# Moving small operations between VectorE, GpSimd and ScalarE, and one more stage in the output LayerNorm pipeline

### Which function is being tuned?

```python
h = x @ w_in + b_in                      # q | k | v | z (2x1024) | gate_a | gate_g
y_a = sliding_window_attention(q, k, v, sinks) @ w_branch_attn
y_g = (u * (tril(W_s) @ layer_norm(v_gelu) + b_s)) @ w_branch_gmlp   # u, v_gelu = split(gelu(z))
x = layer_norm(alpha * x + (sigmoid(gate_a) * y_a + sigmoid(gate_g) * y_g) @ w_out)
x = layer_norm(alpha * x + square(relu(x @ w_up)) @ w_down)
# attention, window 128, blocks of 128 queries against 256 keys, 16 query heads on 4 key heads:
m = maximum(max(scores), sink)
p = exp(scores - m)
out = (p / (sum(p) + exp(sink - m))) @ v
```

### What does the change do?

The scalar steps of `ln_stats` after the aggregation (variance plus epsilon, the power, minus mean times the result) all go to GpSimd, in four operations where there were three on two engines. In attention the difference of the sink and the maximum goes to GpSimd, the reciprocal becomes a power of -1 on GpSimd and is emitted with its addition ahead of the unit's other work (`att_C1a`), and the copy of the transposed attention block goes from ScalarE to VectorE. In the output stage the normalization (`o_B1`) and the affine part (`o_B`) become separate stages, one step apart; the buffers of that stage are fixed ones in place of the rotating ones, and the first up products come one step later. `ln_normalize` and `ln_affine` are the two halves of the old `ln_apply`, which the second LayerNorm still calls.

```diff
@@ -244,6 +244,7 @@
         ones_bf = sb("ones_bf", [128, 128], BF16)
         Cg = sb("Cg", [128, 8, 128], F32)
         mhalf = sb("mhalf", [128, 1])
+        cm1 = sb("cm1", [128, 4])
         amask = sb("amask_s", [128, 512], BF16)
         amask0 = sb("amask0_s", [128, 512], BF16)
         identb = sb("identb", [128, 128], BF16)
@@ -339,6 +340,7 @@
         P.op("dve", lambda e: e.memset(ones_bf[:], 1.0), writes=[B_c["ones_bf"]])
         P.op("dve", lambda e: e.memset(epsc[:], EPS), writes=[B_c["eps"]])
         P.op("dve", lambda e: e.memset(mhalf[:], -0.5), writes=[B_c["mhalf"]])
+        P.op("dve", lambda e: e.memset(cm1[:], -1.0), writes=[B_c["mhalf"]])
         s2, bs2 = nscr()
         ld("sp", s2[0:1, :], bzv_d[:, :], [bs2])
         s3, bs3 = nscr()
@@ -451,13 +453,25 @@
             P.op("dve", lambda e: e.bn_stats(out=stt[:, 0:6], in_=src_ap[:, 0:512]), reads=[src_buf], writes=[bst])
             P.op("dve", lambda e: e.bn_stats(out=stt[:, 6:12], in_=src_ap[:, 512:1024]), reads=[src_buf], writes=[bst])
             P.op("dve", lambda e: e.bn_aggr(out=stt[:, 12:14], in_=stt[:, 0:12]), reads=[bst], writes=[bst])
-            P.op("dve", lambda e: e.tensor_scalar(out=stt[:, 14:15], in0=stt[:, 13:14], scalar1=EPS, scalar2=None, op0=ALU.add),
-                 reads=[bst], writes=[bst])
+            P.op("pool", lambda e: e.tensor_tensor(out=stt[:, 14:15], in0=stt[:, 13:14], in1=epsc[:, 0:1], op=ALU.add),
+                 reads=[bst, B_c["eps"]], writes=[bst])
             P.op("pool", lambda e: e.tensor_tensor(out=stt[:, 15:16], in0=stt[:, 14:15], in1=mhalf[:, 0:1], op=ALU.pow),
                  reads=[bst, B_c["mhalf"]], writes=[bst])
-            P.op("dve", lambda e: e.scalar_tensor_tensor(out=stt[:, 16:17], in0=stt[:, 12:13], scalar=-1.0, in1=stt[:, 15:16],
-                                                         op0=ALU.mult, op1=ALU.mult), reads=[bst], writes=[bst])
+            P.op("pool", lambda e: e.tensor_tensor(out=stt[:, 17:18], in0=stt[:, 12:13], in1=cm1[:, 0:1], op=ALU.mult),
+                 reads=[bst, B_c["mhalf"]], writes=[bst])
+            P.op("pool", lambda e: e.tensor_tensor(out=stt[:, 16:17], in0=stt[:, 17:18], in1=stt[:, 15:16], op=ALU.mult),
+                 reads=[bst], writes=[bst])
             return stt, bst
+
+        def ln_normalize(src_ap, src_buf, stt, bst):
+            P.op("act", lambda e: e.activation(out=src_ap, in_=src_ap, func=AF.Identity, bias=stt[:, 16:17], scale=stt[:, 15:16]),
+                 reads=[src_buf, bst], writes=[src_buf])
+
+        def ln_affine(src_ap, src_buf, gamma_ap, beta_ap, dst_ap, dst_bufs):
+            P.op(ENG_LN_G, lambda e: e.tensor_tensor(out=src_ap, in0=src_ap, in1=gamma_ap, op=ALU.mult),
+                 reads=[src_buf, B_ln], writes=[src_buf])
+            P.op(ENG_LN_B, lambda e: e.tensor_tensor(out=dst_ap, in0=src_ap, in1=beta_ap, op=ALU.add),
+                 reads=[src_buf, B_ln], writes=dst_bufs)
 
         def ln_apply(src_ap, src_buf, stt, bst, gamma_ap, beta_ap, dst_ap, dst_bufs):
             P.op("act", lambda e: e.activation(out=src_ap, in_=src_ap, func=AF.Identity, bias=stt[:, 16:17], scale=stt[:, 15:16]),
@@ -608,8 +622,8 @@
                 bpts = Buf("pts")
                 P.op("act", lambda e: e.activation(out=praw16[:, 0:1024], in_=Sall, func=AF.Exp, bias=stt[:, 1:2], scale=0.125),
                      reads=[B_ps[b2], B_ps[b2 + 1], bst], writes=[bpraw])
-                P.op("dve", lambda e: e.tensor_scalar(out=stt[:, 8:12], in0=negsink[:, hk * 4:hk * 4 + 4], scalar1=stt[:, 1:2], scalar2=None,
-                                                      op0=ALU.subtract),
+                P.op("pool", lambda e: e.tensor_tensor(out=stt[:, 8:12], in0=negsink[:, hk * 4:hk * 4 + 4], in1=stt[:, 1:2].broadcast_to([128, 4]),
+                                                       op=ALU.subtract),
                      reads=[bst, B_c["negsink"]], writes=[bstB])
                 P.op("act", lambda e: e.activation(out=stt[:, 12:16], in_=stt[:, 8:12], func=AF.Exp, scale=-1.0), reads=[bstB], writes=[bstB])
                 c.update(bstB=bstB, bstC=bstC, bpts=bpts)
@@ -657,16 +671,22 @@
                 mm_group(fo, [bpraw, c["bpts"], B_V], [B_ps[bo]])
                 c.update(bo=bo, Ov=Ov)
 
+            def att_C1a(u):
+                c = ctx[u]
+                stt, bo, Ov = c["stt"], c["bo"], c["Ov"]
+                bstB, bstC = c["bstB"], c["bstC"]
+                P.op("dve", lambda e: e.tensor_tensor(out=stt[:, 16:20], in0=Ov[:, :, 64:65].rearrange("p j o -> p (j o)"),
+                                                      in1=stt[:, 12:16], op=ALU.add),
+                     reads=[B_ps[bo], bstB], writes=[bstC])
+                P.op("pool", lambda e: e.tensor_tensor(out=stt[:, 20:24], in0=stt[:, 16:20], in1=cm1[:, 0:4], op=ALU.pow),
+                     reads=[bstC, B_c["mhalf"]], writes=[bstC])
+
             def att_C(u):
                 blk, hk = units[u]
                 c = ctx[u]
                 stt, bst, bo, Ov = c["stt"], c["bst"], c["bo"], c["Ov"]
                 ablk16, bablk = ablk_of[blk]
                 bstB, bstC = c["bstB"], c["bstC"]
-                P.op("dve", lambda e: e.tensor_tensor(out=stt[:, 16:20], in0=Ov[:, :, 64:65].rearrange("p j o -> p (j o)"),
-                                                      in1=stt[:, 12:16], op=ALU.add),
-                     reads=[B_ps[bo], bstB], writes=[bstC])
-                P.op("dve", lambda e: e.reciprocal(out=stt[:, 20:24], in_=stt[:, 16:20]), reads=[bstC], writes=[bstC])
                 P.op("dve", lambda e: e.tensor_tensor(
                     out=ablk16[:, hk * 256:(hk + 1) * 256].rearrange("p (j d) -> p j d", j=4), in0=Ov[:, :, 0:64],
                     in1=stt[:, 20:24].unsqueeze(2).broadcast_to([128, 4, 64]), op=ALU.mult),
@@ -685,10 +705,10 @@
                             r = e.transpose(out=ATp[:, e_, :], in_=ablk16[:, e_ * 128:(e_ + 1) * 128], identity=identb[:])
                         return r
                     mm_group(fa, [bablk, B_c["identb"]], [B_ps[bt]])
-                    P.op("act", lambda e: e.activation(out=attnT[:, :, blk * 128:(blk + 1) * 128], in_=ATp, func=AF.Copy),
+                    P.op("dve", lambda e: e.tensor_copy(out=attnT[:, :, blk * 128:(blk + 1) * 128], in_=ATp),
                          reads=[B_ps[bt]], writes=[B_attnT])
 
-            run_pipeline(len(units), [att_B2, att_A, att_B1, att_B3, att_C, att_C2], [3, 0, 2, 4, 5, 6])
+            run_pipeline(len(units), [att_B2, att_C1a, att_A, att_B1, att_B3, att_C, att_C2], [3, 5, 0, 2, 4, 5, 6])
 
             chk(2)
             B_uT = [Buf("uT%d" % e) for e in range(8)]
@@ -831,7 +851,7 @@
                 state["xres"] = 1 - xi
                 row0 = g * G + blk * 128
                 P.op("sp", lambda e: e.dma_start(out=xres[xi][:], in_=x_d[row0:row0 + 128, :]), writes=[B_xres[xi]], dma=True)
-                r1, br1 = nscr()
+                r1, br1 = scr[blk % 3], B_scr[blk % 3]
                 P.op("dve", lambda e: e.scalar_tensor_tensor(out=r1[:, :], in0=xres[xi][:], scalar=ALPHA,
                                                              in1=ps[:, b2:b2 + 2, :].rearrange("p b n -> p (b n)"),
                                                              op0=ALU.mult, op1=ALU.add),
@@ -839,11 +859,15 @@
                 stt, bst = ln_stats(r1[:, :], br1)
                 octx[blk].update(r1=r1, br1=br1, stt=stt, bst=bst)
 
+            def o_B1(blk):
+                c = octx[blk]
+                ln_normalize(c["r1"][:, :], c["br1"], c["stt"], c["bst"])
+
             def o_B(blk):
                 c = octx[blk]
-                ln_apply(c["r1"][:, :], c["br1"], c["stt"], c["bst"], lnbuf[:, 0, :], lnbuf[:, 1, :], x1[:, blk, :], [B_x1[blk]])
-                xb, bxb = nscr()
-                xb16 = xb[:].bitcast(BF16)[:, 0:1024]
+                ln_affine(c["r1"][:, :], c["br1"], lnbuf[:, 0, :], lnbuf[:, 1, :], x1[:, blk, :], [B_x1[blk]])
+                xb, bxb = scr[3], B_scr[3]
+                xb16 = xb[:].bitcast(BF16)[:, (blk % 2) * 1024:(blk % 2 + 1) * 1024]
                 P.op("act", lambda e: e.activation(out=xb16, in_=x1[:, blk, :], func=AF.Copy), reads=[B_x1[blk]], writes=[bxb])
                 c.update(xb16=xb16, bxb=bxb)
 
@@ -866,7 +890,7 @@
             Prog.alias_after([B_hT_lo], [B_attnT])
             B_hT = [B_hT_lo, None]
 
-            def up_unit(fh, fi, th):
+            def up_unit(fh, fi, th, sq_half=None):
                 fidx = fh * 16 + fi
                 slot, bslot = acquire((g, "up", fidx // 4))
                 wv = slot[:, :].rearrange("p (k n) -> p k n", k=8)
@@ -879,19 +903,23 @@
                                      rhs=x1T[:, k, th * 512:(th + 1) * 512], start=(k == 0), stop=(k == 7))
                     return r
                 mm_group(f, [bslot, B_x1T], [B_ps[b]])
-                sq, bsq = nscr()
```

(19 more changed lines are left out.)

### What does the profiler show before the change?

How to read it: one execution, slowest core, us unless ns; L and a number is a source line. 1 busy time by engine, 2 the same in 40 slices (tenths; PEclk the granted TensorE clock), 3 DMA queues, 4 the chain that set the end, 5 groups by cost and what they waited for, 6 DMA issues and landing times.

```text
span 1428.5 us, 18257 instructions; the slowest of 8 cores (1407.6 to 1428.5 us)
## 1 busy us (share of the span) xinstructions
PE 1178.2 (82%) x6440; PEld 555.6 (39%) x6440; DVE 593.3 (42%) x1076; ACT 440.2 (31%) x590; POOL 100.1 (7%) x138
## 2 busy tenths in 40 slices
PE   2886669997975599999988875899988648999994
PEld 0354433443432244444434443344433213444441
DVE  3037734622246332134631566254223743213366
ACT  0347744321114231032132667342111333202211
POOL 3000001100010000000030000010001000001000
PEclk9998979999987799999998589899999879999997
DMA  9980000617186443094169200043255533407211
GB/s 188 136 120 1 2 1 0 94 25 101 17 136 137 88 70 49 0 164 77 70 126 157 43 1 1 1 68 51 27 91 76 132 59 74 74 0 123 55 45 74
DMA packets 87677, 98.47 MB, mean 69 GB/s; under 512 B 18722, under 2 KB 74402, under 8 KB 87076
## 3 DMA queue, kind: packets, MB, share of 16 engines
q0 software_dynamic: 81248, 74.98, 36.3%
q1 hardware_dynamic: 6340, 22.33, 4.5%
HBM read 163.88 MB, written 8.39 MB: 121 GB/s over the span
## 4 chain that ended last, share of the span: by engine, by line
PE 67%; DVE 11%; ACT 7%; DMA 7%; issue 6%; POOL 1%; DVEq 0%; ACTq 0%; POOLq 0%; SPq 0%
PE ps L878 16%; PE ps L783 15%; PE ps L928 12%; PE ps L496 5%; PE ps L716 4%; DMA ring<-w_in 3%; ACT scr L641 3%; PE ps L826 3%; DMA xT_s<-xT 3%; PE ps L542 2%; PE ps L630 2%; DVE stat L601 2%; DVE scr L465 2%; PE ps L589 2%; DVE stat L451 1%
## 5 line engine op out<-in xcount | busy, mean ns | idle before, releaser
L878 PE MATMUL ps<-regC,ring 128*128 128x512 bf16 x1024 | 235.1, 393 | 47.5 <-ACT regC L862 47.5
L928 PE MATMUL ps<-ring,regA 128*128 128x512 bf16 x1024 | 225.0, 383 | 9.1 <-DVE regA L884 9.1
L878 PEld LDWEIGHTS ps<-regC,ring 128*128 128x128 bf16 x1024 | 102.6, 101 | 177.1 <-issue 65.4
L883 ACT ACTIVATE scr<-ps 128x512 f32<-128x512 f32 x128 | 76.4, 597 | 284.3 <-PE ps L878 229.8
L884 DVE SCALAR_TENSOR_TENSOR regA<-ps,scr 128x512 bf16<-128x512 f32 x128 | 88.5, 692 | 174.0 <-ACT scr L883 174.0
L928 PEld LDWEIGHTS ps<-ring,regA 128*128 128x128 bf16 x1024 | 100.8, 99 | 133.3 <-issue 15.5
L783 PE MATMUL ps<-xT_s,ring 128*128 128x512 bf16 x512 | 120.2, 389 | 13.2 <-DMA ring<-w_in 13.2
L496 PE MATMUL ps<-xT_s,ring 128*128 128x512 bf16 x512 | 118.3, 389 | 7.8 <-DMA xT_s<-xT 4.3
L630 PE MATMUL ps<-identb,scr 128*128 128x128 bf16 x512 | 48.9, 252 | 64.8 <-ACT scr L641 64.7
L601 DVE TENSOR_REDUCE stat<-ps 128x1 f32<-128x1024 f32 x64 | 78.3, 1223 | 45.6 <-PE ps L594 45.0
L609 ACT ACTIVATE scr<-ps,stat 128x1024 bf16<-128x1024 f32 x64 | 71.3, 1113 | 71.5 <-DVE stat L603 66.9
(11 more groups left out here) (97 smaller groups left out, 1210.3 us busy)
## 6 DMA issues: line engine op xcount, KB each, us to landing
ring<-w_in POOLq DMA_DIRECT2D x20, 1024.0 KB, 17.6
ring<-w_up POOLq DMA_DIRECT2D x16, 1024.0 KB, 13.9
ring<-w_down POOLq DMA_DIRECT2D x16, 1024.0 KB, 13.3
xres<-x SPq DMA_DIRECT2D x16, 512.0 KB, 8.2
y<-scr SPq DMA_DIRECT2D x16, 512.0 KB, 2.7
lnbuf<-lnrep SPq DMA_DIRECT2D x4, 1024.0 KB, 7.3
ring<-w_bra POOLq DMA_DIRECT2D x4, 1024.0 KB, 10.4
ring<-w_brg POOLq DMA_DIRECT2D x4, 1024.0 KB, 9.9
```

The source lines that it names most:

```text
L878: r = e.matmul(ps[:, b, :], lhsT=wv[:, k, (fidx % 4) * 128:(fidx % 4 + 1) * 128], rhs=x1T[:, k, th * 512:(th + 1) * 512], start=(k == 0), ...
L883: P.op("act", lambda e: e.activation(out=sq[:, 0:512], in_=ps[:, b, :], func=AF.Square), reads=[B_ps[b]], writes=[bsq])
L928: r = e.matmul(ps[:, b2 + half, :], lhsT=hT[:, fi, blk * 128:(blk + 1) * 128], rhs=wd[fi // 4][:, fi % 4, half * 512:(half + 1) * 512], st ...
```

### How long did it take before?

| what | value |
|---|---|
| time, median of two runs | 1437.32 us |
| the profiled execution's own time | 1430.03 us |
| its span, from the first to the last instruction, on the slowest core | 1428.5 us |
| busy: PE / DVE / ACT / POOL | 1178.2 / 593.3 / 440.2 / 100.1 us |
| attention of group 0, 93 to 203 us: PE / DVE / ACT busy, granted clock | 71.00 / 73.44 / 74.45 us, 0.88 |
| attention of group 1, 782 to 898 us: PE / DVE / ACT busy, granted clock | 81.53 / 71.28 / 74.06 us, 0.76 |
| output stage of group 0, 402 to 500 us: PE / DVE / ACT busy, granted clock | 57.58 / 50.39 / 28.84 us, 0.77 |
| output stage of group 1, 1094 to 1190 us: PE / DVE / ACT busy, granted clock | 54.91 / 50.17 / 29.04 us, 0.79 |
| second LayerNorm of group 1, 1352 to 1428.5 us: PE / DVE busy | 55.41 / 44.04 us |

### What was predicted before the run?

The prediction took TensorE as the bound in large products, with waits for short work on other engines in three stretches. Its terms, 14 + 19 + 16 - 10, made 39 us less than 1437.3: 1398, stated as 1402 us, range 1374 to 1430.

### Faster or slower?

The kernel now needs 4.2% more time.

The changed kernel took 1498.56 us (median), the kernel before 1441.48 us beside it: the ratio is 1.0416, with a 95% interval from 1.038 to 1.0452. The ratio leaves out the slow runs of both kernels, in which the cores of a die show a lower granted clock, while the two medians include them. It is slower by 4.2%; I had forecast 1402 us.

The account below looks back on a forecast made before the run.

Parts of the forecast that it names:

- its work falls from about 7.1 to 5.9 us a block: Output stage: VectorE, without its idling for GpSimd and two small operations, saves 1.2 us for 16 blocks, 19 us less.
- The term of 16 us for the ends of the output stage: Output stage: the later affine step lets the last steps' up products overlap with it, 8 us less per group.
- Attention, 14 us less: Attention: operations taken off VectorE and ScalarE, partly on the chain, save 0.22 us for each of 64 units.
- The second LayerNorm, 10 us more: Last LayerNorm, not pipelined: three more GpSimd operations, less two of VectorE, add about 0.6 us for each of 16 blocks.
- The slower way that I named: LayerNorm and attention: small GpSimd operations over 1 us beside busy VectorE, 1470 us; slower by over 2% had chance 0.05.

### Why was the prediction wrong?

The prediction was 1402 us, faster; the kernel took 1498.6 us, 4.2% slower (ratio 1.0416, interval 1.038 to 1.0452).

**The main cause** is the order in which two stages of the output pipeline are emitted, with one dependency record for two blocks' buffers. The copy to bf16 of block t-2 is emitted before the transposes of block t-3; both write and read halves of one scratch tile under one record, so the transposes wait for a copy that they don't need, and that copy waits for everything that VectorE does for the newest block. Output product, sum, statistics, affine step, copy and transposes then run one after the other, 13.0 us a block, and the stage took 122.0 and 121.9 us instead of 94.5 and 92.0. That is 57.4 of the 66.5 us by which the profiled spans differ. The same kernel with nothing changed but a record for each half took 1438.2 us (ratio to before 1.0028), its stages 91.9 and 92.0 us. The output-stage part alone, put into the kernel before, took 1496.2 us (ratio 1.0455).

**The step that failed: "its work falls from about 7.1 to 5.9 us a block".** VectorE's busy time in the stage did fall, from 48.3 to 45.6 us, and so did its wait for GpSimd. But I took the sum of VectorE's work for the time of a step, and had not followed what TensorE's transposes wait for in the new order of emission. The size was fair: with a record for each half the middle blocks came 6.0 to 6.3 us apart, where the kernel before had 7.1 to 7.6 us; with the shared record they came 12.9 to 13.7 us apart. What undid that term was in the diff: `scr[3], B_scr[3]` for both parities of the block, and `o_B` ahead of `o_C` in the list. The term stood for 19 us less in my sum; the two stages came out 57 us longer.

**The term of 16 us for the ends of the output stage**, where the later affine step was to let the up products overlap with it, failed by the same order, in another queue. Even with a record for each half the last steps took 12.7 us, because ScalarE's copy to `x1T`, for which the up products wait, stood behind the bf16 copy of the next block. The kernel before has this loop too (up products at 460.68, 479.64 and 491.82 us, each after 6.4 to 8.8 us of waiting for that copy). With transposes and affine step exchanged in the order of emission, one line, the last steps took about 7.5 us, the stage 74.3 and 73.7 us, and the kernel 1400.6 us (ratio 0.9755, interval 0.9722 to 0.9788). The change together with this exchange takes the two stages from 186.5 to 148.0 us, 38.5 us, about the 35 us of my two terms (19 + 16); the change as made could not collect them. That the two sums are near is no proof of the terms: with a record for each half and the old order the two stages took 183.9 us, 2.6 us less than before, so the rest came by an exchange that I had not foreseen, and what that exchange would bring in the kernel before was not run. The Trainium skill says on its page "PSUM — Partial Sum Buffer", in the section "Engine vs sequencer instructions", that the queues of ScalarE, VectorE and GpSimd are strict first in, first out. The trace of the kernel with a record for each half agrees, with transposes done by 469.9 us whose evacuation began at 475.0 us.

**Attention, 14 us less, was wrong.** The attention part alone took 1436.2 us (ratio 1.0014). VectorE's busy time in attention of group 0 fell from 73.4 to 65.1 us and ScalarE's from 75.5 to 67.9 us, while the stretch went from 112.7 to 116.3 us. I had credited 7 us a group of the moved work to the chain. The chain of the kernel before holds only 5.3 and 4.3 us of it in the two groups, and in the changed kernel the power on GpSimd, 1.007 us in place of a reciprocal of 0.178 us, puts 3.1 us a group back on it. VectorE's maximum, which the change leaves alone, has 16.1 us of the chain of group 0 before and after. This is read from the two traces; no run moved the copy and the power one at a time.

**The second LayerNorm, 10 us more, was right.** Its chain went from 8.25 to 8.78 us a block, 0.53 us for 16 blocks, 8.5 us; the stretches grew by 9.3 us. I had put the single operations at 0.3 to 0.55 us; they took 0.19 to 0.20 us beside an idle VectorE, with about 0.14 us from the end of one to the start of the next. The statistics part alone came out even (ratio 0.9993), since it also took 10.6 us from the two output stages of the old pipeline.

**The slower way that I named was not the one that came.** It was that GpSimd's small operations grow beside VectorE, priced at 1470 us; all slower outcomes had a chance of 0.05. They did grow, an addition from 0.19 to 1.02 us and the power from 0.55 to 1.54 us, but with the same long operations and a record for each half the loss was gone, and with the power at its old 0.55 us and the shared record it was there in full. What I left out was a wait made by the program's own bookkeeping.

### What carries over to other kernels?

Where a program derives its semaphores from the order of emission, a deeper pipeline needs two checks in the source: that two blocks in flight never share a dependency record, and that within a step the stage of the older block is emitted before that of the younger one. Walk through one step and write down, for each queue, which block's instruction stands first and what it waits for; the exchange of two stages in one line took the changed kernel from a ratio of 1.0416 to 0.9755, about 95 us. The same pattern is left in one more place, untested: the squares of the up products are halves of `scr[4]` under one record, and in the kernel with the stages exchanged the second square waits 0.94 us, up to 467.39 us, for VectorE to have read the first. An engine's busy time is a step's time only if no loop through another engine's queue closes within it.

### What did the runs show of the hardware?

- A small GpSimd operation that starts beside a VectorE product of two SBUF tensors ends soon after that product: the 128x1 addition took 1.02 us instead of 0.19 and ended 0.05 us after it, the power 1.54 instead of 0.55 us and ended 0.40 us after it. The start-to-start distances show it too: 459.13, 460.30, 461.98 us beside the products, against 709.97, 710.30, 710.98 us with VectorE idle. The Trainium skill, page "SBUF — State Buffer", section "SBUF: two separate sides", says that the two engines share a port pair as an exclusive lock, held for the whole instruction, also for a VectorE operation with two SBUF inputs against a GpSimd operation that reads SBUF. The trace agrees. Beside VectorE operations that read PSUM the durations hardly varied: the 32 powers of 128x4 values in attention of group 0 took 1.006 to 1.033 us each, one of them at 121.14 us beside the maximum that VectorE took from PSUM at 121.22 us.
- The power of 128x4 values took 1.007 us on GpSimd in attention, that of 128x1 values 0.55 us; a 128x4 subtraction took 0.198 us.
- The copy of 128x1024 bf16 values from PSUM took 0.692 us on VectorE and 1.015 us on ScalarE.
- TensorE's granted clock was lower in the output stages with longer waits: 0.72 and 0.68 with about 7 us of waiting ahead of each block's transposes, 0.89 and 0.87 with waits of 1.5 to 3.5 us ahead of transposes and up products; each is a mean over stretches at the two levels of 1.2 and 2.4 GHz. The 16 products of a block, where they follow such a wait, took 4.53 to 5.89 us in the first and mostly 3.62 us in the second. These products are part of the loop, so part of the 48 us between a stage of the changed kernel and one with the stages exchanged is the clock; how much was not separated.
